# Wider expert tiles in a mixture-of-experts stage: 11 tiles of 256 columns, loaded in 1 KB rows, instead of 22 tiles of 128

## The chip, the cores and the metric

The kernel runs on one core of a Trainium2 chip. The metric is the device time of one execution in microseconds (us), as the median of several runs. 1 MB is 10^6 bytes here.

## The reference, cut to what matters

A two-layer decoder over 256 tokens of width 1024, in fp32. The first layer is a time-mixing layer with a dense feed-forward part, the second an attention layer whose feed-forward part is a mixture of 8 experts, of which each token uses 2. The change touches only the experts:

```python
def swiglu(x, w_gate_up, w_down):
    gate, up = jnp.split(x @ w_gate_up, 2, axis=-1)
    return (jax.nn.silu(gate) * up) @ w_down

def moe_swiglu(x, w_router, w_gate_up, w_down):
    ...
    for e in range(N_EXPERTS):
        y = y + combine[..., e:e + 1] * swiglu(x, w_gate_up[e], w_down[e])
    return y
```

Each expert has `w_gate_up` of 1024 x 5632 floats (2816 gate columns, then 2816 up columns; 23.07 MB) and `w_down` of 2816 x 1024 floats (11.53 MB): 34.6 MB an expert, 276.8 MB for eight.

## The kernel before, in words

**A pass.** The experts are worked through in passes, one for each expert (`pe.Fori(0, EXPERTS)` and the same loop on the other engines), with up to three extra passes behind `If` blocks for experts that more than 128 tokens chose. In a pass the tokens of the expert are gathered with a one-hot matrix into `gathered_hi/lo` (128 slots), multiplied through the expert, and scattered back into `x_tok`.

**Products.** fp32 accuracy comes from three matmuls: `product` (line 624 is its `mm`) takes hi*hi, hi*lo and lo*hi, where hi is the value rounded to fp32r and lo the rest. So each weight is split on the chip: ScalarE copies a piece of the raw weights into `w_hi` (`hi_parts`, its copy is line 1138), VectorE subtracts into `w_lo` (`lo_parts`, line 1932), and TensorE waits on `lo_done` for the piece.

**Tiles and pieces.** The 2816 hidden columns are cut into FT = 22 tiles of 128. A tile has three pieces of 1024 floats a partition: gate and up for the first four blocks of the contraction (part 0), for the other four (part 1), and the down rows (part 2). Gate/up of a tile is 24 matmuls with 256 moving columns, down is 6 with 512. `plan_pass` gives the order of the 66 pieces: the down piece of tile j-2 comes behind the gate/up pieces of tile j. `w_hi` and `w_lo` are rings of PIECES = 6 pieces; piece r may be written once piece r-6 was used (`piece_used`).

**Loads.** SyncE (`pass_loads`, lines 595 and 597) issues for each tile two gate/up transfers of 512 KB (gate and up apart, each with 8 rows of 512 B a partition) and one down transfer of 512 KB (4 KB rows). The raw weights have SLOTS = 8 slots of one tile (12 KB a partition, 96 KB in all); a slot is loaded again once the pieces of its last tile are split (`lo_done`). All transfers of the kernel go through the one queue of SyncE, in the order written.

**Order on each engine within a tile j.** Nothing is dynamic: the code of `expert` on each engine is the order.
- TensorE: gate/up part 0 of tile j; the transpose of the hidden tile j-1 (line 1105); gate/up part 1; down of tile j-2. In the last two steps of a pass the gathers of the next pass stand between the down products, then `gather_slots` (line 1059). The scatters of the pass before stand at j = 1 and 2.
- ScalarE: hi pieces up to six ahead; the copy of the transposed tile j-1 into `exp_ht_hi`; silu of tile j (line 1464).
- VectorE: scatter additions at j = 2 and 3; lo pieces; `exp_ht_lo` of tile j-1; the product silu * up of tile j (line 1960) into `exp_h`.
- GpSimd: one copy of the dispatch matrix a pass (line 2133), in each pass behind the last scatter product of TensorE: a mark at the same place of each pass.

The next pass's first six pieces (AHEAD) are split during the end of a pass.

Of the kernel before, what the change touches and what calls it, by code (L numbers as in the profile page):

```python
# [5 lines left out]
F32 = mybir.dt.float32  # L6
F32R = mybir.dt.float32r
# [6 lines left out]
P = 128  # L14
# [25 lines left out]


# [32 lines left out]
def plan_pass():  # L74

    pieces = []
    for j in range(FT):
        pieces += [(j, 0), (j, 1)]
        if j >= 2:
            pieces.append((j - 2, 2))  # L80
    return pieces + [(FT - 2, 2), (FT - 1, 2)]


MOE_SLOT = [j % SLOTS for j in range(FT)]


def program(nc, x, mem, a_w_in_first, a_mu_first, a_vec, a_w_up, a_a_up, a_g_up, a_r_k, b_w_in,
            w_kv_shared, mem_kv, w_o, ln, ffn_gate_up, ffn_down, router, exp_gate_up, exp_down, out):
    with ExitStack() as ctx:
# [148 lines left out]
        ES = me("exp_silu", [P, P])  # L238
        EH = me("exp_h", [P, P])
        EHH = me("exp_ht_hi", [P, 2, P], F32R)  # L240
        EHL = me("exp_ht_lo", [P, 2, P], F32R)
# [10 lines left out]
        CWC = me("slot_weight", [P, 1])  # L252

# [33 lines left out]
        down_in = [sem(f"down_in{s}") for s in range(SLOTS)]  # L287
# [85 lines left out]
        PER_PASS = [MOE_SLOT.count(s) for s in range(SLOTS)]  # L373
        pass_pieces = plan_pass()
        PP = len(pass_pieces)
        DOWN_AT = {j: pass_pieces.index((j, 2)) for j in range(FT)}
        GU_AT = {j: pass_pieces.index((j, 0)) for j in range(FT)}
# [114 lines left out]
        AHEAD = 6  # L492
# [39 lines left out]
        def _(sp):  # L532
# [45 lines left out]
            def pass_loads(p, e):  # L578
                w = exp_gate_up[0].rearrange("e (k p) (g c) -> e p k g c", p=P, g=2)
                for m, part in pass_pieces:  # L580
                    if part == 1:
                        continue

                    at, split_pieces = (GU_AT, 2) if part == 0 else (DOWN_AT, 1)
                    s = MOE_SLOT[m]
                    before = [x for x in range(m) if MOE_SLOT[x] == s]
                    if before:
                        sp.wait_ge(lo_done, NF + PP * p + at[before[-1]] + split_pieces)  # L588
                    else:
                        last = max(x for x in range(FT) if MOE_SLOT[x] == s)  # L590
                        sp.wait_ge(lo_done, NF + PP * (p - 1) + at[last] + split_pieces)
                    off = SLOT * s
                    if part == 0:
# [28 lines left out]
        def _(pe):  # L622
# [455 lines left out]
            def expert(p):  # L1078
                for j in range(FT + 2):
                    if j < FT:  # L1080

                        pe.wait_ge(eh_ready, p * FT + (j - 1 + MOE_H0))
# [3 lines left out]
                    for pc in range(2):  # L1086
                        if j < FT:
                            r = GU_AT[j] + pc
                            pe.wait_ge(lo_done, p * PP + (NF + r + 1))
                            wh = WH[:, r % PIECES, :].rearrange("p (k c) -> p k c", k=4)  # L1090
                            wl = WL[:, r % PIECES, :].rearrange("p (k c) -> p k c", k=4)
# [5 lines left out]
                        if pc == 0 and 1 <= j <= FT:  # L1097
                            if j == FT:

                                pe.wait_ge(disp_ready, p * 3 + 6)  # L1100
                                pe.wait_ge(cur_ready, p + 2)
                                gather(p, (4, 5))
                            pe.wait_ge(eh_ready, p * FT + (j + MOE_H0))
                            pe.wait_ge(eth_lo, p * FT + (j - 2 + MOE_H0))
# [1061 lines left out]
```

## Time and profile before

| | |
|---|---|
| time before, median of 3 runs | 1602.17 us (1600.12 to 1602.78) |
| span of the profiled execution | 1598.2 us; its own device time is not listed, what lies around the span is taken from the median (4.0 us) |
| TensorE busy | 1487.1 us, 93% of the span |
| TensorE weight loads busy | 1363.6 us, 85% |
| VectorE busy | 1143.1 us, 72% |
| ScalarE busy | 934.0 us, 58% |
| GpSimd busy | 137.8 us, 9% |
| moved by DMA | 355.40 MB, mean 222 GB/s |
| issues of gate/up loads | 352 of 512 KB, median 7.2 us from issue to landing |
| issues of down loads | 176 of 512 KB, median 7.7 us |

Busy times are sums over the instructions of an engine with overlaps counted once. Matmuls are pipelined and the profile models their ends, so their pace is read from the starts of successive ones and not from their durations. The expert stage lies between about 725 and 1567 us of the span.

### The profile page before, as it was taken

How to read it: one execution, taken by the hardware profiler on the slowest of the kernel's cores; microseconds unless marked ns; L12 is line 12 of the kernel's file. 1: busy time of each engine (PE TensorE's matmuls, PEld its weight loads, DVE VectorE, ACT ScalarE, POOL GpSimd, SP SyncE). 2: the span in 40 equal slices, each digit the busy share in tenths (PEclk: the TensorE clock that was granted, in tenths of full speed). 3: DMA queues.
4: the chain of work that ended last, by engine and by line, in shares of the span. 5: the costliest groups of instructions: out<-in, count | busy, mean ns of one | idle time of the engine just before them, and what ended most of it. 6: DMA issues, size and time to landing. Idle time of an engine off the chain costs nothing.

```text
span 1598.2 us, 30275 instructions
## 1 busy us (share of the span) xinstructions
PE 1487.1 (93%) x10529; PEld 1363.6 (85%) x10529; DVE 1143.1 (72%) x1784; ACT 934.0 (58%) x1619; POOL 137.8 (9%) x201
## 2 busy tenths in 40 slices
PE   7998999889999799979999999999999999999993
PEld 7886889779999698768999999998898898988982
DVE  4487564664545554269989989898888887988883
ACT  4655443434444345526777777777776776767761
POOL 2424121210000100220000000000000000000001
PEclk9999999889999899988999999999999999999996
DMA  9431000097564251098999999999999999999991
GB/s 302 140 106 54 1 1 1 1 261 229 171 196 130 95 164 47 2 289 249 327 310 321 321 323 322 321 321 321 321 322 323 321 321 321 321 322 322 322 296 57
DMA packets 478179, 355.40 MB, mean 222 GB/s; under 512 B 11340, under 2 KB 450698, under 8 KB 478090
## 3 DMA queue, kind: packets, MB, share of 16 engines
q1 hardware_dynamic: 478090, 354.26, 76.9%
q8 instruction: 50, 0.82, 0.2%
q14 instruction: 39, 0.32, 0.1%
HBM read 353.17 MB, written 1.05 MB: 222 GB/s over the span
## 4 chain that ended last, share of the span: by engine, by line
PE 54%; SPq 28%; DVE 7%; issue 5%; DMA 3%; ACT 2%; POOL 1%; DVEq 0%; ACTq 0%
PE bank L624 52%; SPq L597 15%; SPq L595 12%; DMA raw<-in_exp_gate_up 2%; DVE w_lo L1932 1%; ACT w_hi L1138 1%; DVE x_tok L1751 1%; PE bank L640 1%; PE bank L1105 0%; DVE x_tok L1746 0%; DVE w_lo L1511 0%; DVE kr L1693 0%; DMA ln_rows<-in_mem 0%; SPq L588 0%; DVE px L1691 0%
## 5 line engine op out<-in xcount | busy, mean ns | idle before, releaser
L1138 ACT ACTIVATE w_hi<-raw 128x1024 fp32r<-128x1024 f32 x660 | 657.2, 1052 | 121.4 <-DMA raw<-in_exp_gate_up 78.6
L1932 DVE TENSOR_TENSOR w_lo<-raw,w_hi 128x1024 fp32r<-128x1024 f32 x528 | 617.6, 1220 | 96.5 <-ACT w_hi L1138 94.7
L624 PE MATMUL bank<-w_hi,gathered_hi 128*128 128x256 f32 x1408 | 410.2, 291 | 0.9 <-ACT slot_weight_next L1138 0.4
L624 PE MATMUL bank<-w_hi,gathered_lo 128*128 128x256 f32 x1408 | 394.5, 280 | 0.0
L624 PE MATMUL bank<-w_lo,gathered_hi 128*128 128x256 f32 x1408 | 394.0, 280 | 0.0
L624 PEld LDWEIGHTS bank<-w_hi,gathered_hi 128*128 128x128 f32 x1408 | 265.8, 189 | 8.7 <-issue 1.1
L624 PEld LDWEIGHTS bank<-w_lo,gathered_hi 128*128 128x128 f32 x1408 | 266.3, 189 | 7.3
L624 PEld LDWEIGHTS bank<-w_hi,gathered_lo 128*128 128x128 f32 x1408 | 265.8, 189 | 0.0
L1511 DVE TENSOR_TENSOR w_lo<-raw,w_hi 128x1024 fp32r<-128x1024 f32 x132 | 158.5, 1237 | 61.4 <-ACT w_hi L1138 61.0
L624 PE MATMUL bank<-w_hi,operand_hi 128*128 128x256 f32 x528 | 153.1, 290 | 4.3 <-DVE operand_lo L1516 4.2
L624 PE MATMUL bank<-w_lo,operand_hi 128*128 128x256 f32 x528 | 150.3, 285 | 0.0
L624 PE MATMUL bank<-w_hi,operand_lo 128*128 128x256 f32 x528 | 150.2, 285 | 0.0
L624 PE MATMUL bank<-w_hi,exp_ht_hi 128*128 128x512 f32 x352 | 139.4, 396 | 0.0
L624 PE MATMUL bank<-w_lo,exp_ht_hi 128*128 128x512 f32 x352 | 139.4, 396 | 0.0
L624 PE MATMUL bank<-w_hi,exp_ht_lo 128*128 128x512 f32 x352 | 139.1, 395 | 0.0
L1464 ACT ACTIVATE exp_silu<-bank 128x128 f32<-128x128 f32 x176 | 48.5, 275 | 125.2 <-PE bank L624 125.1
L624 PEld LDWEIGHTS bank<-w_hi,operand_hi 128*128 128x128 f32 x528 | 102.2, 193 | 6.9 <-issue 4.5
L624 PEld LDWEIGHTS bank<-w_lo,operand_hi 128*128 128x128 f32 x528 | 102.2, 194 | 0.9
L624 PEld LDWEIGHTS bank<-w_hi,operand_lo 128*128 128x128 f32 x528 | 102.2, 193 | 0.0
L624 PE MATMUL bank<-px 128*128 128x128 f32 x624 | 83.2, 282 | 7.2 <-DVE px L1691 5.8
L624 PEld LDWEIGHTS bank<-px 128*128 128x128 f32 x624 | 74.2, 192 | 13.4 <-DVE px L1691 8.8
L624 PE MATMUL bank<-operand_hi,w_hi 128*128 128x256 f32 x288 | 84.4, 293 | 0.2 <-DVE operand_lo L1516 0.2
(334 smaller groups left out, 2253.1 us busy)
## 6 DMA issues: line engine op xcount, KB each, us to landing
raw<-in_exp_gate_up SPq DMA_DIRECT2D x352, 512.0 KB, 7.2
raw<-in_exp_down SPq DMA_DIRECT2D x176, 512.0 KB, 7.7
raw<-in_ffn_gate_up SPq DMA_DIRECT2D x44, 512.0 KB, 5.3
raw<-in_a_w_in_first SPq DMA_DIRECT2D x11, 1024.0 KB, 5.7
raw<-in_ffn_down SPq DMA_DIRECT2D x22, 512.0 KB, 7.1
raw<-in_w_o SPq DMA_DIRECT2D x8, 1024.0 KB, 5.1
raw<-in_w_kv_shared SPq DMA_DIRECT2D x6, 1024.0 KB, 5.0
raw<-in_mem_kv SPq DMA_DIRECT2D x4, 1024.0 KB, 10.2
```

The source lines that it names most:

```text
L595: sp.dma_start(raw_gu(off)[:, :, g, :], w[e, :, :, g, P * m:P * m + P]).then_inc(raw_in[s], 16)
L597: sp.dma_start(RAW[:, off + 2 * PIECE:off + SLOT], exp_down[0][e, P * m:P * m + P, :]).then_inc(down_in[s], 16)
L624: return nc.tensor.matmul(out, lhsT, rhs, start=start, stop=stop, skip_group_check=True)
L640: last = nc.tensor.transpose(b[:, k * T + t * P:k * T + t * P + P], src[:, t, (2 * q + k) * P:(2 * q + k + 1) * P], ID[:, :])
L1138: return nc.scalar.activation(out, in_, ACT.Copy)
L1464: nc.scalar.activation(ES[:, :], bank[j % 2][:, 0:P], ACT.Silu).then_inc(es_ready, 1)
L1511: v.tensor_tensor(WL[:, q % PIECES, :], RAW[:, at:at + PIECE], WH[:, q % PIECES, :].bitcast(F32), ALU.subtract).then_inc(lo_done, 1)
L1751: v.scalar_tensor_tensor(part(t, half), part(t, half), RS[:, t:t + 1], GB[:, 1, HALF * half:HALF * half + HALF], ALU.mult, ALU.add).then_i ...
L1932: v.tensor_tensor(WL[:, r % PIECES, :], RAW[:, at:at + PIECE], WH[:, r % PIECES, :].bitcast(F32), ALU.subtract).then_inc(lo_done, 1)
```

## The change

The experts get a tiling of their own. A tile is MW = 256 hidden columns, there are MT = 11, and a piece has 2048 floats a partition (8 KB); a pass has 33 pieces. The raw weights have 3 slots of 24 KB a partition (72 KB). The ring of split pieces has 4 places of 8 KB in `exp_w_hi` and in `exp_w_lo` (it was 6 of 4 KB each), laid over the old `raw` slots 6 and 7 and the old `w_hi`/`w_lo`; `plan_ring` leaves out a place three times a pass so that the ring closes after 33 pieces, and the three pieces behind a left-out place wait for the piece three before them rather than four. The gate/up weights of a tile come in four transfers of 512 KB (two contraction halves, gate and up), each with rows of 1 KB and, by half, with a semaphore and a reload wait of its own; the down rows of a tile come in one transfer of 1 MB with rows of 4 KB. Gate/up products have 512 moving columns, 24 a tile; down is 12 with 512 a tile. The down product of tile j-1 (not j-2) now stands in step j, behind the transposes of the same tile; the four gathers stand together before the last down product; on ScalarE and VectorE the last piece of a step stands behind the copy or subtraction of the transposed tile. ScalarE waits for the last piece of the front to be used before it splits the first expert piece.

```diff
+MW = 256
+MT = FF // MW
+MPIECE = 4 * 2 * MW
+MPIECES = 4
+MSLOT = 3 * MPIECE
+MSLOTS = 3
...
 def plan_pass():
     pieces = []
-    for j in range(FT):
+    for j in range(MT):
         pieces += [(j, 0), (j, 1)]
-        if j >= 2:
-            pieces.append((j - 2, 2))
-    return pieces + [(FT - 2, 2), (FT - 1, 2)]
+        if j >= 1:
+            pieces.append((j - 1, 2))
+    return pieces + [(MT - 1, 2)]
...
+def plan_ring(n):
+    places, free = [], 0
+    while free % MPIECES or len(places) < n:
+        if len(places) in (n // 4, n // 2, 3 * n // 4) and free - len(places) < -n % MPIECES and places[-1] == free - 1:
+            free += 1
+        places.append(free)
+        free += 1
+    before = []
+    for at in places:
+        held = [r for r in range(n) if places[r] % MPIECES == at % MPIECES and places[r] < at]
+        before.append(held[-1] if held else max(r for r in range(n) if places[r] % MPIECES == at % MPIECES) - n)
+    return [at % MPIECES for at in places], before
...
+        mh = Region(base + 4 * MSLOTS * MSLOT, base + 4 * MSLOTS * MSLOT + 8192)
+        ES = mh("exp_silu", [P, MW])
+        EH = mh("exp_h", [P, MW])
+        EHH = mh("exp_ht_hi", [P, 2, MW], F32R)
+        EHL = mh("exp_ht_lo", [P, 2, MW], F32R)
+        mw = Region(base + 4 * MSLOTS * MSLOT + 8192, base + 4 * (SLOTS * SLOT + 2 * PIECES * PIECE))
+        MWH = mw("exp_w_hi", [P, MPIECES, MPIECE], F32R)
+        MWL = mw("exp_w_lo", [P, MPIECES, MPIECE], F32R)
...
-        AHEAD = 6
+        AHEAD = MPIECES
...
             def pass_loads(p, e):
-                w = exp_gate_up[0].rearrange("e (k p) (g c) -> e p k g c", p=P, g=2)
+                w = exp_gate_up[0].rearrange("e (h k p) (g c) -> e p h k g c", p=P, h=2, g=2)
+                for r, (m, part) in enumerate(pass_pieces):
                     s = MOE_SLOT[m]
+                    earlier = [x for x in range(m) if MOE_SLOT[x] == s]
+                    if earlier:
+                        sp.wait_ge(lo_done, NF + PP * p + pass_pieces.index((earlier[-1], part)) + 1)
                     else:
+                        last = max(x for x in range(MT) if MOE_SLOT[x] == s)
+                        sp.wait_ge(lo_done, NF + PP * (p - 1) + pass_pieces.index((last, part)) + 1)
+                    at = MSLOT * s + MPIECE * part
+                    if part < 2:
+                        gu = RAW[:, at:at + MPIECE].rearrange("p (k g c) -> p k g c", k=4, g=2)
                         for g in range(2):
-                            sp.dma_start(raw_gu(off)[:, :, g, :], w[e, :, :, g, P * m:P * m + P]).then_inc(raw_in[s], 16)
+                            sp.dma_start(gu[:, :, g, :], w[e, :, part, :, g, MW * m:MW * m + MW]).then_inc(raw_in[MSLOTS * part + s], 16)
                     else:
-                        sp.dma_start(RAW[:, off + 2 * PIECE:off + SLOT], exp_down[0][e, P * m:P * m + P, :]).then_inc(down_in[s], 16)
+                        dn = RAW[:, at:at + MPIECE].rearrange("p (q d) -> p q d", q=2)
+                        rows = exp_down[0][e, MW * m:MW * m + MW, :].rearrange("(q p) d -> p q d", q=2)
+                        sp.dma_start(dn, rows).then_inc(down_in[s], 16)
...
             def expert(p):
-                for j in range(FT + 2):
-                    if j < FT:
+                for j in range(MT + 1):
+                    if j < MT:
...
                                 k = 4 * pc + kk
-                                last = product(bank[j % 2][:, 0:T], XGH[:, k, :], XGL[:, k, :], wh[:, kk, :], wl[:, kk, :],
+                                last = product(bank[j % 2][:, :], XGH[:, k, :], XGL[:, k, :], wh[:, kk, :], wl[:, kk, :],
                                                k == 0, k == KT - 1)
                             last.then_inc(piece_used, 1)
+                        if pc == 0 and j:
+                            pe.wait_ge(eh_ready, p * MT + (j + MOE_H0))
+                            pe.wait_ge(eth_lo, p * MT + (j - 2 + MOE_H0))
+                            for q in range(2):
+                                last = nc.tensor.transpose(bank[4 + 3 * ((j - 1) % 2)][:, P * q:P * q + P],
+                                                           EH[:, P * q:P * q + P], ID[:, :])
+                            last.then_inc(et_ready, 1)
+                    if j == MT:
+                        pe.wait_ge(disp_ready, p * 3 + 6)
+                        pe.wait_ge(cur_ready, p + 2)
+                        gather(p, (4, 5, 6, 7))
                     if j in (1, 2):
                         scatter(p, (0, 1) if j == 1 else (2, 3))
-                    if j >= 2:
-                        pe.wait_ge(eth_lo, p * FT + (j - 1 + MOE_H0))
-                        r = DOWN_AT[j - 2]
+                    if j:
+                        pe.wait_ge(eth_lo, p * MT + (j + MOE_H0))
+                        r = DOWN_AT[j - 1]
...
                         last.then_inc(piece_used, 1)
...
-                    act.wait_ge(piece_used, p * PP + (NF + r - PIECES + 1))
+                    act.wait_ge(piece_used, p * PP + (NF + RING_BEFORE[r] + 1))
...
             def expert(p, follow):
                 done = AHEAD
                 nc.scalar.preload_act_table(ACT.Silu)
+                for j in range(MT + 1):
+                    upto = GU_AT[j] + MPIECES if j < MT else PP
+                    hi_parts(p, done, max(upto - 1, done))
+                    if j == MT:
+                        follow(lambda: hi_parts(p + 1, 0, 1))
+                    if j:
+                        act.wait_ge(et_ready, p * MT + j)
+                        copy(EHH[:, (j - 1) % 2, :], bank[4 + 3 * ((j - 1) % 2)][:, 0:MW]).then_inc(eth_hi, 1)
+                    hi_parts(p, max(upto - 1, done), upto)
                     done = max(done, upto)
...
+                gathered(p)
+                follow(lambda: hi_parts(p + 1, 1, 3))
                 gathered_slots(p)
+                follow(lambda: hi_parts(p + 1, 3, AHEAD))
+
+            act.wait_ge(piece_used, NF)
             hi_parts(0, 0, 3)
```

VectorE's `expert` is changed in the same way as ScalarE's: `lo_parts` up to the last but one piece of the step, `exp_ht_lo` of tile j-1, the last piece, then silu * up of tile j.

## Rows read from the trace of the kernel before

**Rows 1.** The page: the chain that ended last, and DMA over 40 slices.
```profile
DMA  9431000097564251098999999999999999999991
GB/s 302 140 106 54 1 1 1 1 261 229 171 196 130 95 164 47 2 289 249 327 310 321 321 323 322 321 321 321 321 322 323 321 321 321 321 322 322 322 296 57
...
PE 54%; SPq 28%; DVE 7%; issue 5%; DMA 3%; ACT 2%; POOL 1%; DVEq 0%; ACTq 0%
```

**Rows 2.** GpSimd's timeline: the mark of passes 1, 2, 4 and 8.
```profile
739.11 1.14 POOL L2133 TENSOR_TENSOR dispatch_t<-dispatch_t_next,ones 128x256 fp32r<-128x256 f32 x1 [17.43 <-PE bank L624]
840.44 1.15 POOL L2133 TENSOR_TENSOR dispatch_t<-dispatch_t_next,ones 128x256 fp32r<-128x256 f32 x1 [100.06 <-PE bank L624]
...
1043.12 1.15 POOL L2133 TENSOR_TENSOR dispatch_t<-dispatch_t_next,ones 128x256 fp32r<-128x256 f32 x1 [100.06 <-PE bank L624]
...
1473.00 1.15 POOL L2133 TENSOR_TENSOR dispatch_t<-dispatch_t_next,ones 128x256 fp32r<-128x256 f32 x1 [106.37 <-PE bank L624]
```

**Rows 3.** Windows of two passes: stretch, its length, busy PE, PEld, DVE, ACT, POOL, clock, DMA share, GB/s.
```profile
739.11:840.44 101.33, 101.23 (x730) 94.70 (x729) 91.18 (x122) 76.76 (x118) 1.27 (x2) 1.00 1.11 318
...
1150.08:1257.71 107.63, 103.82 (x730) 94.96 (x729) 91.21 (x122) 77.01 (x118) 1.28 (x3) 1.00 1.14 321
```

**Rows 4.** TensorE's timeline: the slot transposes that end pass 1 and pass 8.
```profile
828.59 0.38 PE L1059 MATMUL bank<-ident,dispatch 128*128 128x128 f32 x2
```
```profile
1566.42 0.38 PE L1059 MATMUL bank<-ident,dispatch 128*128 128x128 f32 x2
```

**Rows 5.** Waits of SyncE's queue from 676 us on: total, times, longest.
```profile
SPq L595 <- DVE w_lo L1932: 11.8, 2, 11.4
```

**Rows 6.** Windows by the row length then loaded: 512 B, 4 KB, 1 KB, 1 KB.
```profile
1018.00:1025.00 7.00, 7.00 (x51) 6.46 (x50) 6.22 (x10) 4.94 (x10) 0.00 (x0) 1.00 1.20 290
```
```profile
1012.00:1016.00 4.00, 4.00 (x32) 3.78 (x31) 3.98 (x6) 2.97 (x5) 0.00 (x0) 1.00 1.05 389
```
```profile
22.00:28.00 6.00, 6.00 (x55) 6.00 (x54) 2.10 (x2) 2.49 (x3) 0.00 (x0) 1.00 1.10 350
46.50:48.00 1.50, 1.50 (x15) 1.50 (x14) 0.88 (x2) 0.54 (x3) 0.00 (x0) 1.00 1.08 384
```

**Rows 7.** TensorE's timeline in one tile of pass 3: its 1st, 12th, 14th matmul, first down, next tile.
```profile
960.10 0.28 PE L624 MATMUL bank<-w_hi,gathered_hi 128*128 128x256 f32 x1
...
961.38 0.28 PE L624 MATMUL bank<-w_hi,gathered_lo 128*128 128x256 f32 x1
...
961.73 0.28 PE L624 MATMUL bank<-w_lo,gathered_hi 128*128 128x256 f32 x1
...
963.01 0.39 PE L624 MATMUL bank<-w_hi,exp_ht_hi 128*128 128x512 f32 x1
...
964.41 0.28 PE L624 MATMUL bank<-w_hi,gathered_hi 128*128 128x256 f32 x1
```

**Rows 8.** Timelines: how long splits, copies and hand-overs between engines take.
```profile
1002.30 2.95 ACT L1138 ACTIVATE w_hi<-raw 128x1024 fp32r<-128x1024 f32 x3
...
1003.39 3.50 DVE L1932 TENSOR_TENSOR w_lo<-raw,w_hi 128x1024 fp32r<-128x1024 f32 x3 [0.42 <-ACT w_hi L1138]
```
```profile
708.58 1.91 ACT L1138 ACTIVATE operand_hi<-x_tok 128x2048 fp32r<-128x2048 f32 x1 [3.14 <-PE bank L624]
...
724.41 0.38 ACT L1138 ACTIVATE dispatch_t_next<-bank 128x256 fp32r<-128x256 f32 x1 [5.98 <-PE bank L1059]
```
```profile
713.91 2.29 DVE L1516 TENSOR_TENSOR operand_lo<-x_tok,operand_hi 128x2048 fp32r<-128x2048 f32 x1
```
```profile
820.63 0.28 PE L624 MATMUL bank<-w_hi,gathered_lo 128*128 128x256 f32 x1
```
```profile
821.02 0.28 ACT L1464 ACTIVATE exp_silu<-bank 128x128 f32<-128x128 f32 x1 [1.03 <-PE bank L624]
```

**Rows 9.** The start of the first pass: VectorE's first pieces, TensorE's first expert matmul.
```profile
724.14 6.89 DVE L1932 TENSOR_TENSOR w_lo<-raw,w_hi 128x1024 fp32r<-128x1024 f32 x6
```
```profile
725.42 0.58 PE L624 MATMUL bank<-w_hi,gathered_hi 128*128 128x256 f32 x1
```

More of the change, by code:

```diff
@@ L76, in plan_pass @@
     pieces = []
-    for j in range(FT):
+    for j in range(MT):
         pieces += [(j, 0), (j, 1)]
-        if j >= 2:
-            pieces.append((j - 2, 2))
-    return pieces + [(FT - 2, 2), (FT - 1, 2)]
-MOE_SLOT = [j % SLOTS for j in range(FT)]
+        if j >= 1:
+            pieces.append((j - 1, 2))
+    return pieces + [(MT - 1, 2)]
+MOE_SLOT = [j % MSLOTS for j in range(MT)]
+def plan_ring(n):
[10 more added lines that the diff above has]
+    return [at % MPIECES for at in places], before
 def program(nc, x, mem, a_w_in_first, a_mu_first, a_vec, a_w_up, a_a_up, a_g_up, a_r_k, b_w_in,
@@ L286, in program @@
         raw_in = [sem(f"raw_in{s}") for s in range(SEMS)]
-        down_in = [sem(f"down_in{s}") for s in range(SLOTS)]
+        down_in = [sem(f"down_in{s}") for s in range(MSLOTS)]
         hi_done, lo_done, piece_used = sem("hi_done"), sem("lo_done"), sem("piece_used")
@@ L372, in program @@
         MOE_BASE = list(sem_count)
-        PER_PASS = [MOE_SLOT.count(s) for s in range(SLOTS)]
+        PER_PASS = [MOE_SLOT.count(s) for s in range(MSLOTS)]
         pass_pieces = plan_pass()
         PP = len(pass_pieces)
-        DOWN_AT = {j: pass_pieces.index((j, 2)) for j in range(FT)}
-        GU_AT = {j: pass_pieces.index((j, 0)) for j in range(FT)}
+        RING_AT, RING_BEFORE = plan_ring(PP)
+        DOWN_AT = {j: pass_pieces.index((j, 2)) for j in range(MT)}
+        GU_AT = {j: pass_pieces.index((j, 0)) for j in range(MT)}
         last_use = {}
@@ L1092, in expert @@
                             for kk in range(4):
                                 k = 4 * pc + kk
-                                last = product(bank[j % 2][:, 0:T], XGH[:, k, :], XGL[:, k, :], wh[:, kk, :], wl[:, kk, :],
+                                last = product(bank[j % 2][:, :], XGH[:, k, :], XGL[:, k, :], wh[:, kk, :], wl[:, kk, :],
                                                k == 0, k == KT - 1)
                             last.then_inc(piece_used, 1)
[L1097 to L1104, printed above, removed]
-                            nc.tensor.transpose(bank[4 + 3 * ((j - 1) % 2)][:, 0:P], EH[:, :], ID[:, :]).then_inc(et_ready, 1)
+                        if pc == 0 and j:
[5 more added lines that the diff above has]
+                            last.then_inc(et_ready, 1)
@@ L1111, in expert @@
                         pe.wait_ge(lo_done, p * PP + (NF + r + 1))
-                        for half in range(2):
-                            n = slice(512 * half, 512 * half + 512)
-                            last = product(bank[2 + half][:, :], EHH[:, j % 2, :], EHL[:, j % 2, :],
-                                           WH[:, r % PIECES, n], WL[:, r % PIECES, n], j == 2, j == FT + 1)
+                        for q in range(2):
+                            cut = slice(P * q, P * q + P)
+                            for half in range(2):
+                                n = slice(D * q + 512 * half, D * q + 512 * half + 512)
+                                last = product(bank[2 + half][:, :], EHH[:, (j - 1) % 2, cut], EHL[:, (j - 1) % 2, cut],
+                                               MWH[:, RING_AT[r], n], MWL[:, RING_AT[r], n],
+                                               j == 1 and q == 0, j == MT and q == 1)
@@ L1116, in expert @@
                         last.then_inc(piece_used, 1)
-                    if j == FT:
-                        gather(p, (6, 7))
                 gather_slots(p)
@@ L1448, in expert @@
                 nc.scalar.preload_act_table(ACT.Silu)
[L1449 to L1461 removed]
+                for j in range(MT + 1):
[7 more added lines that the diff above has]
+                    hi_parts(p, max(upto - 1, done), upto)
+                    done = max(done, upto)
+                    if j < MT:
                         act.wait_ge(piece_used, p * PP + (NF + GU_AT[j] + 2))
[L1463 to L1464 removed]
+                        act.wait_ge(eh_ready, p * MT + (j + MOE_H0))
+                        nc.scalar.activation(ES[:, :], bank[j % 2][:, 0:MW], ACT.Silu).then_inc(es_ready, 1)
                     if j == 0:
@@ L1936, in expert @@
                 done = AHEAD
-                for j in range(FT + 1):
+                for j in range(MT + 1):
                     if j in (2, 3):
```

82 lines of the change are left out of this document (25 added, 57 removed).

## The prediction, made before the changed kernel was run

> **What bounds the kernel now.** I read the page first. From 680 us to the end of the experts DMA is full at 320 to 323 GB/s in nearly every slice, and the chain that ended last gives 28% of the span to SyncE's queue and 54% to TensorE [rows 1]. So two resources are close to each other, and the next question is which sets each pass. GpSimd's mark stands at the same place of every pass [rows 2]: the first three passes take 101.33 us each ((1043.12 - 739.11) / 3), the next four (1473.00 - 1043.12) / 4 = 107.47. The windows of a short and of a long pass show the same work on every engine; in the short one TensorE is busy for 101.23 of 101.33 us, in the long one for 103.8 of 107.6, while DMA runs at 321 GB/s [rows 3]. 34.6 MB at 321.5 GB/s are 107.6 us: the long passes go at the pace of the loads. The short ones live on what was loaded ahead, eight tiles, 12.6 MB. After 676 us SyncE's queue waits for a free slot for 11.8 us in all, 11.4 of them at once, when the first eight tiles are in and nothing is split yet [rows 5]; for the rest of the stage it is behind its slots. So the engine bound is 101.33 us a pass, the load bound 107.6, and the second decides from the fourth pass on.
>
> **The loads.** Per pass they are 23.07 MB of gate/up and 11.53 MB of down. Where only gate/up rows of 512 B were in flight the rate was 290 GB/s, where mostly down rows of 4 KB were, 389 [rows 6]: 79.6 + 29.6 = 109.2 us, near the 107.6 seen. Rows of 1 KB are in the trace too, in the loads of the first layer: 350 GB/s over 6 us and 384 over 1.5 us [rows 6]. I take the longer window, 350, and keep 290 (no gain) and 384 as the ends. The pass's loads become 65.9 + 29.6 = 95.5 us (89.7 to 109.2). Below 101.3 us they no longer decide; that needs 23.07 / (101.3 - 29.6) = 322 GB/s for 1 KB rows. The Trainium skill, DMA: Bandwidth & Descriptors, section Why small descriptors are slow, charges some 3 cycles a packet on top of one for each 32 bytes; by that estimate 1 KB rows gain a factor (32/35) / (16/19) = 1.086 on 512 B rows, or 315 GB/s, and a pass's loads would take 102.9 us; the row has a factor of 1.21, so the trace does not agree on the size.
>
> **TensorE.** In a tile of pass 3 the starts of the 256-column matmuls stand (961.38 - 960.10) / 11 = 0.116 us apart, those of the six 512-column ones (964.41 - 963.01) / 6 = 0.233, and the transpose costs 0.35 - 2 x 0.116 = 0.12 [rows 7]. The cost goes with the columns, so half as many gate/up matmuls of twice the width save nothing: 24 x 0.233 + 12 x 0.233 + 2 x 0.12 = 8.63 us for a new tile, against 2 x 4.31 = 8.62 for two old ones [rows 7]. Gathers, scatters and slot products are unchanged. TensorE's bound stays 101.3 us a pass.
>
> **ScalarE and VectorE.** A piece of 2048 takes 1.91 us on ScalarE and 2.29 us on VectorE by other instructions of that size, against 2.95 / 3 and 3.50 / 3 for 1024 [rows 8]. A pass of VectorE falls from 91.2 [rows 3] by 66 x 1.167 - 33 x 2.25 = 2.8 and some 3 for fewer, longer products to about 85; ScalarE goes from 77.0 to about 72. Both fit below 101.3; this is work beside TensorE and costs nothing, as long as the pieces come in time.
>
> **Does each piece come in time?** This is the risk, since the down product now stands one step closer to its transpose and all pieces are twice as long. Let T be the end of gate/up part 1 of tile j-1. TensorE then has down j-2 to T+2.80, part 0 of tile j to T+5.60, transposes to T+5.84, part 1 to T+8.64, which is the next T. From the start of the last matmul to ScalarE's next instruction 0.39 us pass [rows 8]. ScalarE: silu T+0.3 to 0.7, two pieces to T+4.5, the transposed tile at about T+6.1 to 6.5 (0.38 us for 256 columns [rows 8]), the third piece to T+8.45. VectorE: it ends the third piece of the step before at T+2.15, the product silu * up at T+2.55 (wanted at 5.60), the first piece at T+4.9 (wanted at 5.84), the second at T+7.15, `exp_ht_lo` at T+7.5 (wanted at 8.64), the third at T+10.8 (wanted at T+11.44). Every one has 0.6 us or more to spare. The closed loop is the tightest: transposes, hand-over 0.5, copy 0.38, split 1.91 and 2.29, hand-over to TensorE up to 0.4, part 0 of the next tile 2.80, transposes again: 8.3 us against the 8.62 us of a tile. The waits for a left-out ring place fall 0.5 us after ScalarE would start, inside its idle 1.6 us: nothing. SyncE's waits are for pieces nine back, some 26 us of TensorE's work, of which splits and landing take about 12: hidden.
>
> **Ends of a pass.** After the last transposes the four gathers stand together; gather 6 needs ScalarE's copy of gather 4, which now stands behind the copy of the transposed tile: I put it at 0.1 us of idle TensorE. At tile 2 VectorE adds the first scatters (1.3 us) before its piece, and that piece comes some 0.3 us late; at tile 3 it is just in time. That is 0.4 us a pass, 3.2 us in all; the ends are 0 (all covered) and 2 us a pass (both scatter steps uncovered).
>
> **Start.** The first expert matmul stood right behind VectorE's first piece, 724.14 + 1.17 [rows 9]; a piece of 2.29 puts it 1.1 us later. ScalarE's first three pieces take 2.9 us more, ahead of a gather copy that then waits on TensorE anyway. The new wait for the last front piece lies long past by then: nothing.
>
> **Sum**, against the profiled span of 1598.2 us. All eight passes at 101.33: the seven marks give back (1473.00 - 739.11) - 7 x 101.33 = 24.6. The last pass ran from its mark to its slot transposes in 93.42 us, the first in 89.48 [rows 2, 4]: 3.9 more. 28.5 in all, less 3.2 and 1.1: 24.2 us. The span becomes 1574.0. The median lies 4.0 us above the span, so I predict 1578 us, 1.5% less.
>
> **Rivals.**
> - *Row length gains nothing* (chance 0.04, slower). If 1 KB rows also run at 290, the loads still decide, and less is loaded ahead: before the first split frees a place SyncE has eight pieces in, 8.4 MB rather than 12.6. What is left then is 268.4 MB rather than 264.2, and it starts 1.1 us later: 4.2 MB at 321.5 GB/s are 13.1 us, so 1602 + 14 = 1616 us. It decides where the rest would take more than today's 822 us, that is below a mean of 327 GB/s, or below 303 for 1 KB rows. The Trainium skill, same page, section Specifications, puts line rate at 512 B and more, which is this rival; the trace's 290 against 389 and 350 speaks against it [rows 6].
> - *The tile loop is too long* (0.07, slower). If the loop from transposes to transposes exceeds 8.62 us, every tile pays. The 28.5 us are used up at 28.5 / 88 = 0.32 us a tile, so from 8.95 us on the kernel is slower; at 9.2 us it costs 88 x 0.58 = 51: 1629 us. For it: two engines in strict order, each with a piece in front of a short link. Against: 8.3 us from rows, with the hand-over to TensorE taken long.
> - *Part of the gain goes to late pieces or to loads* (0.12, still faster). Two us a pass at the scatter steps and gathers give 16 in place of 3.2: 1591. 1 KB rows at about 308 GB/s (104.5 us of loads a pass, 811 us for the rest instead of 822) would give about the same.
> - *It cancels out* (0.03): the same at 3.5 us a pass, 1602.
> - A faster TensorE from 512-column matmuls is excluded by the 0.233 against 2 x 0.116.
>
> **How the numbers follow.** The forecast has 0.74, from 1574 (no stall at all), and some us less for what I can't see, to 1584. I extend the range up through most of the partial case, to 1596, and take 1569 as the low end: that leaves out less than 2 in 10. A change of 0.2% (3 us) is about what a measurement can tell. Faster 0.86, same 0.04, slower 0.10.
>
> **What would show it.** GpSimd's marks 101 to 102 us apart in all eight passes; TensorE busy in all but one or two us of a pass; matmuls of 512 columns 0.233 apart; SyncE's queue waiting for `w_lo` in every pass, with DMA below full; about 350 GB/s in gate/up stretches. Wrong are marks above 103 us with DMA full (row length), or TensorE waiting in every tile for `w_lo` or `exp_ht_lo` (the loop).

## The result and the profile after

The changed kernel takes 1562.14 us (median of 4 runs, 1559.58 to 1563.65), the kernel before 1601.31 us in runs beside it: a ratio of 0.9751, 95% interval 0.9737 to 0.9765, or 39 us less. I predicted 1578 in a range of 1569 to 1596: the sign was right, but the gain was larger than forecast and the time lies below the range.

The page of the changed kernel, its DMA share and GB/s over 40 slices and the chain that ended last; beside [rows 1]:

```profile
span 1561.8 us, 23721 instructions
...
DMA  9441000067755433054989999999999999999960
GB/s 292 137 133 55 1 1 1 1 177 232 223 165 175 135 108 108 1 167 149 363 296 366 365 316 368 326 351 368 314 367 339 338 367 312 366 347 337 366 236 30
...
PE 90%; DVE 6%; issue 2%; ACT 1%; POOL 1%; DMA 0%; SPq 0%; DVEq 0%; ACTq 0%
```

SyncE's queue had 28% of the chain and has none; TensorE had 54% and has 90%. The GB/s row no longer stands at 321 in every slice but swings between 312 and 368. GpSimd's marks, beside [rows 2]:

```profile
753.42 1.25 POOL L2162 TENSOR_TENSOR dispatch_t<-dispatch_t_next,ones 128x256 fp32r<-128x256 f32 x1 [28.95 <-PE bank L651]
853.40 1.24 POOL L2162 TENSOR_TENSOR dispatch_t<-dispatch_t_next,ones 128x256 fp32r<-128x256 f32 x1 [98.61 <-PE bank L651]
...
1453.92 1.24 POOL L2162 TENSOR_TENSOR dispatch_t<-dispatch_t_next,ones 128x256 fp32r<-128x256 f32 x1 [98.71 <-PE bank L651]
```

(1453.92 - 853.40) / 6 = 100.09 us a pass, each of them within 0.02 us of that. So the late passes lost 7.4 us, and the early ones 1.25 us, which I had not forecast. The window of one pass (columns as in [rows 3]) and the waits of SyncE's queue from 676 us on (beside [rows 5]):

```profile
1153.68:1253.76 100.08, 100.08 (x466) 81.89 (x465) 87.85 (x67) 72.39 (x63) 1.36 (x2) 1.00 1.02 345
```

```profile
SPq L620 <- DVE exp_w_lo L1962: 293.3, 135, 27.8
SPq L624 <- DVE exp_w_lo L1962: 112.8, 69, 8.1
```

TensorE is busy for the whole of the pass, at full clock. The queue waits 204 times for a free slot, 406 us in all, where it waited 11.8 us: it is ahead of the engines now. VectorE (87.9 us) and ScalarE (72.4) have room. TensorE in one tile of pass 3 (beside [rows 7]): transposes, second matmul of gate/up part 1, the last before the down products, first and last of the down products, next gate/up, next transposes.

```profile
1001.37 0.38 PE L1128 MATMUL bank<-ident,exp_h 128*128 128x128 f32 x2
...
1001.83 0.39 PE L651 MATMUL bank<-exp_w_lo,gathered_hi 128*128 128x512 f32 x1
...
1004.16 0.39 PE L651 MATMUL bank<-exp_w_hi,gathered_lo 128*128 128x512 f32 x1
1004.39 0.39 PE L651 MATMUL bank<-exp_w_hi,exp_ht_hi 128*128 128x512 f32 x1
...
1006.88 0.40 PE L651 MATMUL bank<-exp_w_hi,exp_ht_lo 128*128 128x512 f32 x1
1007.12 0.39 PE L651 MATMUL bank<-exp_w_hi,gathered_hi 128*128 128x512 f32 x1
...
1009.91 0.38 PE L1128 MATMUL bank<-ident,exp_h 128*128 128x128 f32 x2
```

A tile takes 1009.91 - 1001.37 = 8.54 us, not 8.63. Gate/up matmuls stand (1004.16 - 1001.83) / 10 = 0.233 us apart, as before. The down ones stand (1007.12 - 1004.39) / 12 = 0.2275 apart, where the same shape stood 0.233 apart in [rows 7]. That is 12 x 0.0058 = 0.07 us a tile, 0.77 us a pass. Summed from start to start over a whole pass (941.78 to 1043.12 before, 1053.58 to 1153.68 after), the down products take 30.6 us before and 29.9 after, gate/up with the transposes 64.6 and 63.9, the gathers 3.5 and 3.6, the scatters 1.9 in both: about 0.75 of the 1.25 us lie in the down products, about 0.6 in gate/up, and the gathers take some 0.15 back. VectorE in the same tile:

```profile
1004.00 2.29 DVE L1962 TENSOR_TENSOR exp_w_lo<-raw,exp_w_hi 128x2048 fp32r<-128x2048 f32 x1 [0.65 <-ACT exp_w_hi L1168]
```

This piece ends at 1006.29 and the gate/up matmul that needs it starts at 1007.12: 0.83 us to spare in the tightest loop.

**Where the 36.4 us between the two spans lie.** ScalarE's copy into `dispatch_t_next` ahead of pass 1 and the slot transposes that end pass 1 and pass 8, beside [rows 8] and [rows 4], with the first expert matmul, beside [rows 9]:

```profile
727.20 0.38 ACT L1168 ACTIVATE dispatch_t_next<-bank 128x256 fp32r<-128x256 f32 x1 [5.98 <-PE bank L1086]
```

```profile
729.27 0.79 PE L651 MATMUL bank<-exp_w_hi,gathered_hi 128*128 128x512 f32 x1 [1.18 <-DVE exp_w_lo L1962]
...
830.58 0.38 PE L1086 MATMUL bank<-ident,dispatch 128*128 128x128 f32 x2
...
1531.20 0.38 PE L1086 MATMUL bank<-ident,dispatch 128*128 128x128 f32 x2
```

From the copy to the end of pass 8 it is 842.0 us before and 804.0 after: 38.0 less. Passes 2 to 8 took 1566.42 - 828.59 = 737.8 us, 28.5 more than seven of 101.33: that is what the loads no longer cost. Eight passes of 100.09 rather than 101.33 are 10.0 more; the start takes 0.5 back. In this one execution the stage starts 2.8 us later, and the part behind it is 1.2 us shorter.

### The profile page after: what moved, and what is told of

The parts are those of the page before. It is cut to its first block, busy times and chain, and to the rows that moved or that the text cites. A ratio compares the mean times of both kernels' runs of the same rounds, so it can differ in the third digit from the quotient of the medians.

```text
span 1561.8 us, 23721 instructions
## 1 busy us (share of the span) xinstructions
PE 1470.0 (94%) x8417; PEld 1262.1 (81%) x8417; DVE 1116.9 (72%) x1344; ACT 897.8 (57%) x1179; POOL 138.5 (9%) x201
## 4 chain that ended last, share of the span: by engine, by line
PE 90%; DVE 6%; issue 2%; ACT 1%; POOL 1%; DMA 0%; SPq 0%; DVEq 0%; ACTq 0%
PE bank L651 87%; PE bank L1128 1%; DVE x_tok L1781 1%; PE bank L667 1%; DVE x_tok L1776 0%; DVE w_lo L1541 0%; DMA ln_rows<-in_mem 0%; PE bank L979 0%; DVE bn L1759 0%; POOL rstd L2123 0%; DVE operand_lo L1546 0%; DVE px L1721 0%; DVE kr L1723 0%; DVE extra_is L1916 0%; DVE al L1720 0%
## 5 line engine op out<-in xcount | busy, mean ns | idle before, releaser
L1962 DVE TENSOR_TENSOR exp_w_lo<-raw,exp_w_hi 128x2048 fp32r<-128x2048 f32 x264 | 599.7, 2290 | 74.2 <-ACT exp_w_hi L1168 73.0
L1168 ACT ACTIVATE exp_w_hi<-raw 128x2048 fp32r<-128x2048 f32 x264 | 498.6, 1911 | 18.8 <-PE bank L651 18.7
L651 PE MATMUL bank<-exp_w_hi,gathered_hi 128*128 128x512 f32 x704 | 286.5, 407 | 1.2 <-DVE exp_w_lo L1962 1.2
L651 PE MATMUL bank<-exp_w_lo,gathered_hi 128*128 128x512 f32 x704 | 278.7, 396 | 0.0
L651 PE MATMUL bank<-exp_w_hi,gathered_lo 128*128 128x512 f32 x704 | 278.3, 395 | 0.0
L1541 DVE TENSOR_TENSOR w_lo<-raw,w_hi 128x1024 fp32r<-128x1024 f32 x132 | 158.5, 1237 | 62.7 <-ACT w_hi L1168 62.3
L1168 ACT ACTIVATE w_hi<-raw 128x1024 fp32r<-128x1024 f32 x132 | 133.5, 1054 | 37.8 <-PE bank L651 21.7
L651 PE MATMUL bank<-exp_w_hi,exp_ht_lo 128*128 128x512 f32 x352 | 137.5, 391 | 0.0
L651 PE MATMUL bank<-exp_w_hi,exp_ht_hi 128*128 128x512 f32 x352 | 137.5, 391 | 0.0
L651 PE MATMUL bank<-exp_w_lo,exp_ht_hi 128*128 128x512 f32 x352 | 137.0, 389 | 0.0
```

The lines of the kernel that those rows point to most:

```text
L651: return nc.tensor.matmul(out, lhsT, rhs, start=start, stop=stop, skip_group_check=True)
L1168: return nc.scalar.activation(out, in_, ACT.Copy)
L1541: v.tensor_tensor(WL[:, q % PIECES, :], RAW[:, at:at + PIECE], WH[:, q % PIECES, :].bitcast(F32), ALU.subtract).then_inc(lo_done, 1)
L1962: v.tensor_tensor(MWL[:, RING_AT[r], :], RAW[:, at:at + MPIECE], MWH[:, RING_AT[r], :].bitcast(F32), ALU.subtract).then_inc(lo_done, 1)
```

## Experiments

Each stands against the kernel before on the same chip (median 1600.4 to 1602.1 us there). All are edits of the changed kernel but experiment 7, which edits the kernel before; "marks" are GpSimd's. The diffs show only the lines that carry an edit; waits, counts and names that change with them are left out.

**1. Is the division of the loads needed?** Gate and up come in one 1 MB transfer each per tile, ScalarE waits for both transfers before it splits either half, and the reload waits until both halves are split:

```diff
-    sp.dma_start(gu[:, :, g, :], w[e, :, part, :, g, MW * m:MW * m + MW]).then_inc(raw_in[MSLOTS * part + s], 16)
+    sp.dma_start(gu[:, :, g, :], w[e, :, :, g, MW * m:MW * m + MW]).then_inc(raw_in[s], 16)
```

> The changed kernel with the gate/up loads of a tile undivided: two transfers of 1 MB (gate, up), each over all eight contraction blocks, rows still 1 KB; both pieces of the tile wait for both, and a slot's gate/up part is loaded again when both its pieces are split. Theory (rows of 1 KB lift the loads above the matmul pace, the division is not needed): 1562 us within 3, marks 100.1 us apart. Rival (the division keeps the loads flowing): marks above 101 us, 1570 us or more.

1560.36 us, ratio 0.9745 (0.9728 to 0.9761), marks 100.10 us apart. With three slots the division brings nothing. Experiments 8 to 10 come back to it.

**2. Row length alone.** Experiment 1, with each transfer cut by columns into two, so that the rows are 512 B again and everything else stays:

```diff
+    for c in (0, P):
+        col = MW * m + c
+        sp.dma_start(gu[:, :, g, c:c + P], w[e, :, :, g, col:col + P]).then_inc(raw_in[s], 16)
```

> The undivided kernel with the same four 512 KB transfers a tile as the changed one, but each over 128 columns and all eight contraction blocks, so that rows are 512 B again and everything else is that of the undivided kernel. Theory (row length is what the loads gain by): gate/up stretches fall to about 290 GB/s, DMA is full, marks from the second or third pass on about 107.6 us apart, 1605 to 1618 us. Rival (row length is not it, but larger pieces and buffers): below 1570 us.

1615.84 us, ratio 1.0084 (1.006 to 1.0109), 55.5 us slower than experiment 1. The window of a late pass:

```profile
1183.83:1291.39 107.56, 102.01 (x466) 81.57 (x465) 86.91 (x67) 72.03 (x63) 1.37 (x2) 1.00 1.15 321
```

The same 107.6 us a pass at 321 GB/s as before [rows 3]. Experiment 1 with rows of 1 KB is fast and this one with 512 B is not, so the row length is what the loads gained by. The price of my first rival, 1616 us, is near this median of four runs that spread from 1612 to 1623 us; that they meet within 1 us is in part luck.

**3. What do the loads take when nothing else decides?** The lo*hi product (the third of the three, the low part of the stationary operand times `w_hi`) is left out of gate/up and down of the experts, so that TensorE is out of the way:

```diff
-    last = product(bank[j % 2][:, :], XGH[:, k, :], XGL[:, k, :], wh[:, kk, :], wl[:, kk, :],
+    last = two_terms(bank[j % 2][:, :], XGH[:, k, :], XGL[:, k, :], wh[:, kk, :], wl[:, kk, :],
```

> The changed kernel without the lo*hi product in gate/up and down (w_hi and w_lo with the hi operand remain), so TensorE has a third less to do in the experts and no longer decides. Theory (1 KB rows at 350 and 4 KB rows at 389 GB/s): DMA full, marks 95.5 us apart, about 1525 us. Rival A (1 KB rows at 384): marks near 90 us, then near VectorE's 88 us of work, 1480 us. Rival B (the closed loop through ScalarE and VectorE, or VectorE's order, decides): marks above 96 us with DMA below full.

1506.62 us, ratio 0.9403 (0.9387 to 0.9419), 18 us below the 1525 that I expected. Window of a pass, and ScalarE's waits from 953 to 1250 us, three passes:

```profile
1025.92:1120.35 94.43, 77.14 (x334) 55.88 (x333) 87.49 (x67) 73.13 (x63) 2.17 (x3) 1.00 1.08 366
```

```profile
ACT exp_w_hi L1172 <- DMA raw<-in_exp_gate_up: 35.1, 46, 0.9
ACT exp_w_hi L1172 <- DMA raw<-in_exp_down: 14.4, 25, 0.7
```

No engine is busy for the whole pass, ScalarE waits for `raw`, and from 900 us to the end of the stage SyncE's queue waits for no slot: the loads set 94.4 us, at 366 GB/s. I had put them at 95.5 us. The miss in the time is 17 us between the first mark and the last (651.4 us for seven passes where 7 x 95.5 are 668.5): the first two passes, which live on what was loaded ahead, take only 87.5 and 91.9 us, and I had priced them like the others. If the down rows go at 389 GB/s [rows 6], the gate/up part is 94.4 - 29.6 = 64.8 us, 356 GB/s. By the same split experiment 2 has 78.0 us at 512 B, a factor of 1.20. The Trainium skill, DMA: Bandwidth & Descriptors, section Why small descriptors are slow, gives 1.086 (my estimate from its cycles): these runs have more than twice that effect.

**4. How much room has the tile loop?** Two slots (experiment 6), and ScalarE copies 2048 columns once more ahead of the first piece of each of nine tiles:

```diff
+    if pc == 0 and m >= 2:
+        copy(ZZ[:, :], RAW[:, at:at + MPIECE])
```

> The two-slot kernel with a second copy of 2048 floats a partition on ScalarE (1.85 us) just ahead of the split of each gate/up part 0 from tile 2 on, nine times a pass, written to unused memory. Theory (the closed loop transposes, copy, split, gate/up part 0 has 0.8 us to spare in a tile of 8.54): each of the nine tiles grows by 1.85 - 0.83 = 1.0 us, marks 109.3 us apart, 1635 us. Rival (the loop has more to spare, the delay is hidden): below 1600 us. Rival (all of it shows, there is nothing to spare): 9 x 1.85 = 16.7 us a pass, 1695 us.

1635.42 us, ratio 1.0213 (1.0197 to 1.0228), marks 109.34 us apart (one goes from 973.65 to 1083.00). (109.34 - 100.08) / 9 = 1.03 us a tile. The added copy is recorded as 1.91 us and its successor starts 1.81 us behind it (1008.61 and 1010.42 are one pair), so 0.8 to 0.9 us were hidden, as the 0.83 of the trace said. My second rival (the tile loop) is a real mechanism; it was 0.8 us away, not the 0.3 I worked out.

**5. Is the pass shorter because the matmuls are wider?** Every 512-column gate/up matmul becomes two of 256:

```diff
+    for g in range(2):
+        o = slice(MW * g, MW * g + MW)
+        last = product(bank[j % 2][:, o], XGH[:, k, :], XGL[:, k, :], wh[:, kk, o], wl[:, kk, o],
+                       k == 0 and g == 0, k == KT - 1)
```

> The changed kernel with each gate/up matmul of 512 columns as two of 256 (gate, up), 48 a tile as before the change, everything else kept. Theory A (the pace goes with the columns; the faster down matmuls are not due to the width of their neighbours): 0.1167 us a 256-column matmul, down still 0.2275, marks 100.1 us apart, 1562 us. Rival B (down matmuls run at 0.2275 only beside 512-column gate/up ones): down back at 0.2333, marks 100.8 us or more. Rival C (width itself saves): gate/up slower than 0.1167, marks above 101 us.

1565.03 us, ratio 0.9772 (0.9747 to 0.9798), marks 100.40 us apart. Twice as many gate/up matmuls cost 0.3 us a pass: width explains at most 0.3 of the 1.25 us, and the down products stay near 0.2275 apart (30.0 us a pass against 29.9). Gate/up with the transposes takes 64.1 us a pass here: with the widths of the kernel before and `gathered_hi/lo` where they were, it is still some 0.5 us below the 64.6 of before. What brought that, no run tells.

**6. Is it where the stationary operand lies?** The stationary operand of a matmul is the one loaded into the array first (`exp_ht_hi/lo` for down, `gathered_hi/lo` for gate/up); the weights move through it. For the down products one thing changed that did not for gate/up: `exp_ht_hi/lo` went from behind the weight ring down to 74 KB of the partition (counted from the start of `raw`), `gathered_hi/lo` stayed above 144 KB. First `gathered_hi` alone and `exp_ht_hi/lo` change places; then (with two slots, at the same addresses, to make room) `gathered_hi/lo` go to 48 KB as well:

```diff
-    XGH = me("gathered_hi", [P, KT, P], F32R)
+    EHH = me("exp_ht_hi", [P, 2, MW], F32R)
+    EHL = me("exp_ht_lo", [P, 2, MW], F32R)
...
-    EHH = mh("exp_ht_hi", [P, 2, MW], F32R)
-    EHL = mh("exp_ht_lo", [P, 2, MW], F32R)
+    XGH = mh("gathered_hi", [P, KT, P], F32R)
```

> The changed kernel with gathered_hi and exp_ht_hi/exp_ht_lo exchanged in SBUF: gathered_hi goes to the place beside exp_silu and exp_h, exp_ht_hi/lo to where gathered_hi was. Theory (the place of the stationary operand sets 0.2275 or 0.2333): gate/up matmuls with gathered_hi fall to about 0.2275 and down ones rise to 0.2333, marks near 99.7 us, 1559 us. Rival (it is something else about the down product): both paces unchanged, 0.2333 and 0.2275, 1562 us.

1564.14 us, ratio 0.9765 (0.9749 to 0.9781), marks 100.44 us apart. Down products of one tile, first down and next gate/up:

```profile
1005.14 0.39 PE L651 MATMUL bank<-exp_w_hi,exp_ht_hi 128*128 128x512 f32 x1
...
1007.94 0.40 PE L651 MATMUL bank<-exp_w_hi,gathered_hi 128*128 128x512 f32 x1
```

(1007.94 - 1005.14) / 12 = 0.2333: with its stationary operand high again, the same product is slow again. The other half of the theory came only in part, and the 1559 us with it: `gathered_hi` is the stationary operand of two of the three gate/up products, and together they take 41.6 us a pass, from start to start, where they took 42.0; 0.0058 us each would have been 1.0. `gathered_lo`, the operand of the third, was still high and stands between them. Gate/up gave back about 0.4 us a pass and down lost 0.7. The two-slot kernel by itself:

```diff
-MSLOTS = 3
+MSLOTS = 2
```

> The changed kernel with two slots of raw weights instead of three (6 pieces of 1 MB loaded ahead, not 9), everything else and every address kept. Theory (a load is waited for 17 us behind its place's split, splits and landing take about 12): no change, marks 100.1 us apart, 1562 us within 3. Rival (the depth is needed): TensorE waits for w_lo in every tile, marks above 101 us, 1570 us or more.

1562.26 us, ratio 0.9756 (0.9741 to 0.9771), marks 100.08 us apart: the third slot brings nothing here. With `gathered_hi/lo` low as well:

```diff
+    mz = Region(base + 4 * 2 * MSLOT, base + 4 * 3 * MSLOT)
+    XGH = mz("gathered_hi", [P, KT, P], F32R)
+    XGL = mz("gathered_lo", [P, KT, P], F32R)
```

> The two-slot kernel with gathered_hi and gathered_lo in the freed 24 KB, below exp_silu and the ring of split pieces; exp_ht_hi/lo stay where they are. Theory (a stationary operand there gives 0.2275 us a 512-column matmul instead of 0.2333): the 264 gate/up matmuls of a pass save 264 x 0.0058 = 1.5 us, marks 98.6 us apart, about 1550 us. Rival (only part of it, as with gathered_hi alone, where a pass lost 0.36 us and not 0.77): marks 99 to 100 us. Rival (place is nothing): 1562 us.

1550.94 us, ratio 0.9686 (0.9672 to 0.9699), 11 us faster than the change. Two marks, and the end of a tile's gate/up:

```profile
1048.83 1.25 POOL L2163 TENSOR_TENSOR dispatch_t<-dispatch_t_next,ones 128x256 fp32r<-128x256 f32 x1 [97.45 <-PE bank L652]
1147.65 1.24 POOL L2163 TENSOR_TENSOR dispatch_t<-dispatch_t_next,ones 128x256 fp32r<-128x256 f32 x1 [97.44 <-PE bank L652]
```

```profile
1002.87 0.39 PE L652 MATMUL bank<-exp_w_hi,gathered_hi 128*128 128x512 f32 x1
...
1005.36 0.39 PE L652 MATMUL bank<-exp_w_hi,gathered_lo 128*128 128x512 f32 x1
1005.59 0.38 PE L1129 MATMUL bank<-ident,exp_h 128*128 128x128 f32 x2
```

Passes of 98.82 us and gate/up matmuls (1005.59 - 1002.87) / 12 = 0.2267 us apart. Only addresses differ from the two-slot kernel (the small tensors behind `gathered_lo`, `dispatch` among them, move down by 8 KB with it).

**7. The same move in the kernel before.** `exp_ht_hi/lo` go to 72 KB; raw slots 6 and 7 stay unused for that:

```diff
-MOE_SLOT = [j % SLOTS for j in range(FT)]
+MOE_SLOT = [j % 6 for j in range(FT)]
...
+    mh = Region(base + 4 * 6 * SLOT, base + 4 * 7 * SLOT)
+    EHH = mh("exp_ht_hi", [P, 2, P], F32R)
+    EHL = mh("exp_ht_lo", [P, 2, P], F32R)
```

> The kernel before, with exp_ht_hi/lo moved to where the change puts them (72 KB into SBUF) and raw slots 6 and 7 left unused for that (six slots). Theory of place: the six 512-column down matmuls of a tile start 0.2275 us apart rather than 0.2333, with tiles of 128 columns and everything else as it was; a pass that the loads do not decide (the first two marks) comes at 101.33 - 22 x 6 x 0.0058 = 100.6 us. Rival: the pace of the down matmuls came with the new tiling (their order, or that 12 stand in a row); then they stay at 0.2333 and the first passes at 101.3 us. In both, the loads decide from about the third pass on at 107.5 us a pass, with 3.1 MB less loaded ahead: 3.1 / 0.3215 = 10 us more than before, about 1611 us.

1611.19 us, ratio 1.0058 (1.0041 to 1.0075), the 10 us for less loaded ahead. The first two marks and the six down products of a tile:

```profile
740.33 1.12 POOL L2134 TENSOR_TENSOR dispatch_t<-dispatch_t_next,ones 128x256 fp32r<-128x256 f32 x1 [17.41 <-PE bank L625]
...
841.75 1.14 POOL L2134 TENSOR_TENSOR dispatch_t<-dispatch_t_next,ones 128x256 fp32r<-128x256 f32 x1 [100.17 <-PE bank L625]
```

```profile
804.80 0.39 PE L625 MATMUL bank<-w_hi,exp_ht_hi 128*128 128x512 f32 x1
...
806.20 0.28 PE L625 MATMUL bank<-w_hi,gathered_hi 128*128 128x256 f32 x1
```

The pass takes 101.42 us and the six stand 1.40 / 6 = 0.233 apart. My theory missed here: the low address alone is not enough. In the new layout the pace goes with it (down 0.2275 to 0.2333 when moved high, gate/up 0.233 to 0.2267 when all of it is moved low); in the old one it does not. What else has to hold (the place of the moving pieces, twelve such matmuls in a row) no run tells.

**8. The two best edits together.** Experiment 1 and the last of 6: undivided loads, two slots, the stationary operands of gate/up and down low.

> The two edits that stood alone, together: gate/up in two transfers of 1 MB a tile, and gathered_hi/lo at 48 to 64 KB of SBUF with two raw slots. Neither touches what the other does, and the loads have room (a pass needs 94.4 us of them at the full rate). My theory: marks 98.8 us apart and 1549 to 1551 us, no better than place2 by more than 2 us. Rival: the larger, rarer transfers with only two slots leave the loads behind in places; then ScalarE waits for raw, marks lie above 99.5 us and the time is above 1556 us.

1599.59 us, ratio 0.9988 (0.9977 to 0.9999): a miss by 49 us. Neither edit alone cost anything; together they take back the whole gain. At the end of a pass stand, on SyncE's queue, ScalarE and TensorE:

```profile
1115.46 1.00 SPq L624 DMA_DIRECT2D raw<-in_exp_gate_up  x2
1117.66 8.95 SPq L628 DMA_DIRECT2D raw<-in_exp_down  x2
1132.66 5.26 SPq L624 DMA_DIRECT2D raw<-in_exp_gate_up  x4
```

```profile
1140.99 1.91 ACT L1172 ACTIVATE exp_w_hi<-raw 128x2048 fp32r<-128x2048 f32 x1 [4.49 <-DMA raw<-in_exp_gate_up]
```

```profile
1143.72 3.67 PE L655 MATMUL bank<-dispatch,operand_lo 128*128 128x128 f32 x16 [3.03 <-ACT gathered_hi L1172]
...
1148.15 0.63 PE L655 MATMUL bank<-exp_w_hi,exp_ht_lo 128*128 128x512 f32 x1
1148.58 0.63 PE L655 MATMUL bank<-exp_w_hi,exp_ht_hi 128*128 128x512 f32 x1
```

```profile
1143.00:1150.00 7.00, 6.28 (x23) 5.74 (x24) 5.82 (x5) 4.86 (x5) 0.00 (x0) 0.52 0.87 303
```

Eleven tiles in two slots: tile 10 and the next pass's tile 0 share one. The load of tile 0 is issued at 1132.66, once both gate/up halves of tile 10 are split, and is in at 1140.99, 8.3 us later. ScalarE has been waiting 4.49 us for it, with the copy that the gathers need queued behind the same wait, so TensorE idles for 3.03 us. In the 7 us from 1143 on the granted clock is 0.52, near its lower level of 1.2 GHz, and 512-column matmuls stand 0.43 us apart; up to 1143 it was 0.98. Idle time and slow matmuls make the 105.4 us of a mean pass ((1490.67 - 753.02) / 7) out of 98.8.

**9. Without the move of `gathered`.** Undivided loads and two slots, no address moved.

> Undivided gate/up loads and two slots, gathered_hi/lo where the change has them. My reading of the missed run: with 11 tiles in two slots the first tile of a pass takes the slot of the last tile of the pass before; that load starts only when both halves of the last tile are split, lands 8.3 us after its issue as one 1 MB + 1 MB pair, and comes 4.5 us later than ScalarE wants it; TensorE idles 3 us and then runs at a lower granted clock for some 6 us. Place has no part in it: marks about 106.5 us apart, time 1605 to 1612 us. Rival: the loss came with the faster matmuls of place2 (no room left for the loads); then marks stay at 100.1 to 101 and the time at 1562 to 1570 us.

1603.30 us, ratio 1.0008 (0.9995 to 1.0021), ScalarE waiting at the same place for as long:

```profile
1144.38 1.91 ACT L1171 ACTIVATE exp_w_hi<-raw 128x2048 fp32r<-128x2048 f32 x1 [4.78 <-DMA raw<-in_exp_gate_up]
```

The loss is of slots and division, not of the faster matmuls. The mean pass is (1496.99 - 752.27) / 7 = 106.4 us.

**10. Late issue or late arrival?** Two slots, divided transfers, but a half's reload waits for both halves:

```diff
+    tail = max(part, 1)
-    sp.wait_ge(lo_done, NF + PP * p + pass_pieces.index((earlier[-1], part)) + 1)
+    sp.wait_ge(lo_done, NF + PP * p + pass_pieces.index((earlier[-1], tail)) + 1)
```

> Two slots and four transfers by half, but the reload of half 0 waits for the split of half 1, as in the undivided form; each half still has its own arrival. The issue of the next pass's first load comes 3.3 us later (64.5 us behind the mark rather than 61.2), a half lands some 4 us after it, and ScalarE wants it 68.3 us behind the mark: just in time. If late issue and late arrival add up, each alone costs little: marks 100.1 to 101.5 us apart, time 1562 to 1573 us. Rival, the late issue is the cause by itself: marks at 104 us or more, time above 1590 us.

1562.84 us, ratio 0.9754 (0.9735 to 0.9774), marks between 100.1 and 100.4 us apart. The later issue by itself is covered. So with two slots, transfers of 512 KB that arrive by half are enough to keep the kernel fast. Whether it is the separate arrival or the smaller transfer, and whether an early issue with one arrival would do as well, was not tried.

## Why the prediction was right or wrong

- **What bounds the kernel**: right. With the loads out of the way as the bound, the 28.5 us that I had from the marks came in full. Experiments 1 and 2 show that the row length brought it: larger pieces with rows of 512 B did not.
- **The loads**: 95.5 us a pass predicted, 94.4 measured (experiment 3): right.
- **TensorE's bound of 101.3 us a pass stays**: this is the step that failed, and the largest term of the miss. The pass takes 100.09 us, and that is 10.0 us over eight. 0.77 us a pass are down products at 0.2275 rather than 0.2333 us, which I had taken from [rows 7] as the price of the shape. Experiment 6 shows that addresses set it in this layout; why, stays open. Most of the other 0.5 us lie in the gate/up matmuls; their width explains at most 0.3 (experiment 5), so that a faster TensorE from 512 columns, which I had excluded, is a small part of it; the rest is not settled.
- **The ends of a pass, 0.4 us each, 3.2 in all**: wrong. TensorE is busy for 100.08 of 100.08 us. A tile with a scatter takes 9.48 us, the 8.54 of the others and the scatter's own 0.93, so both scatter steps are covered; the gathers take at most 0.15 us more than before, near the 0.1 I gave them.
- **Does each piece come in time**: right in kind, too tight in size. I put the loop at 8.3 us of 8.62 with a long hand-over; the trace has 0.83 us of room, and experiment 4 agrees.
- **Start**: the first expert matmul stands 729.27 - 727.20 = 2.07 us behind the copy, not 1.01: the 1.1 us predicted. Pass 1 makes up 0.6 of it; net it is 0.5.
- **ScalarE and VectorE**: 72 predicted, 72.4 measured; about 85 predicted, 87.9 measured. It costs nothing either way. Of the 2.9 us that VectorE has more, 1.3 are a slip in my sum: I took 33 x 2.25 where the row has 2.29.
- **Rivals**: row length without gain was refuted by the result; experiment 2 shows what it would have cost. The Trainium skill's rule behind it (DMA: Bandwidth & Descriptors, Specifications: line rate from 512 B on) does not hold in these runs: at 512 B the pass is held at 321 GB/s with DMA full (experiment 2), at 1 KB it moves 366 (experiment 3).
- **The sum**: the stage saved 38.0 us, not 24.2: the 13.8 us between them are 10.0 from the pass, 3.2 from the ends and 0.6 from the start. The parts around the stage took 1.6 back, so the span came 12.2 us below the 1574.0. The forecast lay 15.9 us above the median. 2.1 of the rest are the time around the span: I added 4.0 us, the distance from one execution's span to the median of others, and in the run after it is 1563.65 - 1561.8 = 1.9. The last 1.5 us are that this profiled execution lies above the median of its four.

## What to carry to other kernels

When a bound is lifted, the next one is not exactly what the trace of before shows as "engine busy": its instructions may change pace by a few per cent when operands move to other addresses, so put a margin on both sides of that term. Row length of a DMA is worth measuring in one's own trace at both lengths, since here gate/up loads took 20% longer with rows of 512 B than with 1 KB (with the down rows taken at the same rate in both). Two buffers of slack that each look idle when removed alone can be each other's cover: here the third slot and the division of the gate/up loads each cost nothing to remove, and both together cost 41 us.

## What the runs showed of the hardware

- The same 512-column matmul takes 0.2333 or 0.2267 to 0.2275 us from start to start in the tiles shown, by addresses alone: 0.2333 with the stationary operands of its product above 144 KB of the partition, 0.2275 with them at 74 KB and 0.2267 with them at 48 KB, in the layout with the weight ring between 80 and 144 KB. With `gathered_hi` alone low, the two products that use it gained 0.4 us a pass of the 1.0 that this pace would give (experiment 6). Worth 0.7 to 0.8 us a pass for the 132 down matmuls and 1.3 for the 264 of gate/up, and not seen in the old layout (experiment 7). The mechanism is open.
- A stall of 3.0 us costs TensorE about twice that, 6.6 us a pass (105.4 against 98.8): behind it the granted clock is 0.52 for some 7 us, with matmuls 0.43 us apart (experiment 8). A full pass has the clock at 1.00.
- For the same mix of loads, gate/up rows of 512 B gave 321 GB/s with DMA full and rows of 1 KB 366 (experiments 2 and 3), and by the row length alone the kernel's time went from 1560.36 to 1615.84 us.
